# Attention's PV product with the output transposed, in a two-layer hybrid trunk

## The chip, the cores and the metric

One Trainium2 chip, all 8 cores, one program: cores 0 to 3 work on eight context sequences of 256 tokens each, cores 4 to 7 on one latent sequence of 2048 tokens each, so that every core has 2048 tokens. The cores exchange nothing. The metric is the device time of the slowest core in microseconds (us).

## What is computed

Each of two layers normalises x, projects it to the inputs of three branches (Fourier mixing, retention, grouped-query attention), multiplies each branch by a SiLU gate, merges them by sigmoid gates, projects the sum and adds it to x. The change touches the attention branch only: 8 query heads of width 64 in 2 groups that share a key and value head, blocks of 128 tokens, a window of one block to either side, 512 context tokens, and a sink logit for each head in the softmax's denominator.

```python
def softmax_with_sink(logits, sink):
    s = jnp.broadcast_to(sink.astype(F32)[:, :, None, None], logits.shape[:-1] + (1,))
    p = jax.nn.softmax(jnp.concatenate([logits, s], axis=-1), axis=-1)
    return p[..., :-1]
...
    loc = jnp.einsum('bnqkgd,bnskd->bnkgqs', qb, kb) * scale
    loc = jnp.where(valid[None, :, None, None], loc, -jnp.inf)
    ctx = jnp.einsum('bnqkgd,blkd->bnkgql', qb, k_ctx.astype(F32)) * scale
    p = softmax_with_sink(jnp.concatenate([loc, ctx], axis=-1), sink)
    o = (jnp.einsum('bnkgqs,bnskd->bnqkgd', p[..., :3 * blk], vb)
         + jnp.einsum('bnkgql,blkd->bnqkgd', p[..., 3 * blk:], v_ctx.astype(F32)))
```

## The kernel before

The kernel is written in the raw engine language with a small recording layer, `Sched`: every call of a helper (`mm`, `tr`, `act`, `tt` and so on) appends one instruction to its engine's queue in program order, and adds semaphore waits where tiles overlap. There is no scheduler: an engine's order is the order of the source. Since helpers record everything, most instructions carry a helper's line: L374 is a matmul (`mm`), L380 a transpose on PE (`tr`), L386 an ACT activation, L389 a tensor_tensor on DVE or POOL, L400 scalar_tensor_tensor, L403 a copy; L902 is the reciprocal of the attention block.

A layer runs its stages one after another: the Fourier branch, projections and rotary embedding, retention, the attention's projections (`aqT`, `akT`, kept transposed: head width on partitions, tokens along columns), attention, gates and merge, the output projection and the norm of the next layer. Activations wait in `hT` and `ybuf` (128 partitions, 8 slices, 2048 tokens). The buffer `arena` is shared by the stages. Scores, sums and transposes use PSUM's eight banks `ps[0]` to `ps[7]`.

Attention loops over 16 query blocks b, 2 groups g and 7 chunks ci of 128 keys: the block before (masked by `tprev`), the own one, the block behind (masked by `tnext`), and four of context. All cores run all chunks; a chunk that does not exist for a core gets a bias of -30000.

- `att_front` issues two score matmuls for a chunk, one for the head pairs on partitions 0 to 63 and one on 64 to 127, each 256 columns wide, into a pair of banks from the ring `apairs` (three pairs: 2, 4, 6). ACT takes exp of both into a tile `pt` of 128 keys by 512 columns (4 heads of 128 queries) from the ring `btr` of four. For ci = 0 and ci = 2 POOL multiplies the tile by the band's triangle.
- `att_back` issues PV for a chunk. For each of the 4 heads it loads 128 columns of `pt` as stationary operand and streams `Vaug[:, idx, g, :]` (or `vcx` for context), 64 columns of values and one of ones: the bank `ps[g]` collects for 128 queries 4 x 65 columns, the last of each 65 being the sum of the probabilities.
- After the seventh chunk DVE adds the exponential of the sink logit (`eskp`) to the 4 sums, takes 4 reciprocals per query, and multiplies the 4 x 64 columns into the tile `aotok` (queries on partitions). After the second group PE transposes `aotok` in four 128x128 pieces into a pair of `apairs`, and ACT copies them to `ybuf[:, 4:8, ...]`.
- The loop issues the front of a chunk, and the back of the chunk two places before it (LOOK = 2), also across groups and blocks. PE's order is therefore: scores of chunk i+2, PV of chunk i, scores of chunk i+3, and so on. `Vaug`, `vcx` and the ones in them are set once a layer, before retention.

Of the kernel before, what the change touches and what calls it, by code (L numbers as in the profile page):

```python
# [7 lines left out]
BF = mybir.dt.bfloat16  # L8
# [6 lines left out]
NT = 16  # L15
# [270 lines left out]
def build_nc(debug=False):  # L286
# [63 lines left out]
    aor = Ring([sb(f"aotok{i}", [128, 512], BF) for i in range(2)])  # L350
# [21 lines left out]
    def mm(out, lhsT, rhs, start=True, stop=True, signal=None, check_w=None, skip=False):  # L372
        kw = {"skip_group_check": True} if skip else {}
        S.op("pe", lambda e: e.matmul(out, lhsT, rhs, start=start, stop=stop, **kw),  # L374
             reads=[lhsT, rhs], writes=[out],
             signal=stop if signal is None else signal,
             check_w=start if check_w is None else check_w)
# [10 lines left out]
    def tt(eng, out, in0, in1, op):  # L388
        S.op(eng, lambda e: e.tensor_tensor(out, in0, in1, op), reads=[in0, in1], writes=[out])  # L389
# [84 lines left out]
    try:  # L474
# [65 lines left out]
        for l in range(DEPTH):  # L540
# [95 lines left out]
            Vaug = arena[:, 16384:18464].rearrange("p (t g e) -> p t g e", t=NT, g=2)  # L636
            vcx = arena[:, 18464:18984].rearrange("p (t g e) -> p t g e", t=4, g=2)
            kcx = arena[:, 18984:20008].rearrange("p (g s) -> p g s", g=2)
# [7 lines left out]
            RF = arena[:, 20008:20264].rearrange("p (m i) -> p m i", m=2)  # L646
            RB = arena[:, 20264:20520].rearrange("p (m i) -> p m i", m=2)
# [45 lines left out]
            S.op("pool", lambda e: e.memset(Vaug[:, :, :, 64:65], 1.0), writes=[Vaug[:, :, :, 64:65]])  # L693
            S.op("pool", lambda e: e.memset(vcx[:, :, :, 64:65], 1.0), writes=[vcx[:, :, :, 64:65]])
# [172 lines left out]
            aotoks = {}  # L867
# [21 lines left out]
            def att_back(b, g, ci, kind, idx, pt):  # L889
                ob = g  # L890
                vv = Vaug[:, idx, g, :] if kind == "loc" else vcx[:, idx, g, :]
                for j in range(4):
                    mm(ps[ob][:, j * 65:(j + 1) * 65], pt[:, j * 128:(j + 1) * 128], vv,
                       start=(ci == 0 and j == 0), stop=(ci == 6), signal=(ci == 6 and j == 3),
                       check_w=(ci == 0 and j == 0), skip=True)
                if ci < 6:
                    return
                aotok = aotoks[b]
                oa = ps[ob][:, 0:260].rearrange("p (j e) -> p j e", e=65)
                dg = den[:, g * 4:(g + 1) * 4]  # L900
                tt("dve", dg.unsqueeze(2), oa[:, :, 64:65], eskp[:, g, :].unsqueeze(2), ALU.add)
                S.op("dve", lambda e, dg=dg: e.reciprocal(dg, dg), reads=[dg], writes=[dg])  # L902
                tt("dve",
                   aotok[:, g * 256:(g + 1) * 256].rearrange("p (c q d) -> p q c d", c=2, q=2),
                   ps[ob][:, 0:260].rearrange("p (q c e) -> p q c e", q=2, c=2)[:, :, :, 0:64],
                   dg.rearrange("p (q c) -> p q c", q=2).unsqueeze(3).to_broadcast([128, 2, 2, 64]), ALU.mult)
                if g == 1:
                    bT = apairs.get()
                    for m in range(4):
                        tr(psbf[bT][:, m * 128:(m + 1) * 128], aotok[:, m * 128:(m + 1) * 128])  # L910
                    act(ybuf[:, 4:8, b * 128:(b + 1) * 128], psbf[bT][:, 0:512].rearrange("p (m t) -> p m t", m=4),
                        AF.Copy)

            for b in range(NT):
                aotoks[b] = aor.get()
# [245 lines left out]
```

How the kernel before makes its waits and increments, by code:

```python
        def emit(e, fn=fn, waits=waits, signal=signal, sem=sem):  # L191
            for s, v in waits:
                e.wait_ge(s, v)
            ins = fn(e)
            if signal:
                ins.then_inc(sem, 1)
# [21 lines left out]
        def emit(e, waits=waits, sem=sem, out=out, in_=in_, kw=kw):  # L218
            for s, v in waits:
                e.wait_ge(s, v)
            e.dma_start(out=out, in_=in_, **kw).then_inc(sem, 16)
# [16 lines left out]
        def emit(e, waits=waits):  # L238
            for s, v in waits:
                e.wait_ge(s, v)
```

## Time and profile before

| | us |
|---|---|
| median of 2 runs | 2356.84 |
| lowest and highest run | 2344.68, 2368.99 |
| the profiled execution | 2269.46 |
| its span on the slowest core | 2267.3 |
| spans of the eight cores | 2253.2 to 2267.3 |
| PE, POOL, DVE, ACT busy (share of the span) | 70%, 37%, 33%, 32% |

A busy share says how long an engine had an instruction in work, averaged over all stages. PE stands for matmuls, PEld for loads of the stationary operand. The granted clock is TensorE's: 1.00 is 2.4 GHz, 0.50 is 1.2 GHz. "Idle before" is the time for which an engine had nothing in work just ahead of a group's instructions, with what ended most of it. Matmuls overlap in the pipeline, so the durations of neighbours add up to more than the time that they take together.

### The profile page before, as it was taken

How to read it: one execution, taken by the hardware profiler on the slowest of the kernel's cores; microseconds unless marked ns; L12 is line 12 of the kernel's file. 1: busy time of each engine (PE TensorE's matmuls, PEld its weight loads, DVE VectorE, ACT ScalarE, POOL GpSimd, SP SyncE). 2: the span in 40 equal slices, each digit the busy share in tenths (PEclk: the TensorE clock that was granted, in tenths of full speed). 3: DMA queues.
4: the chain of work that ended last, by engine and by line, in shares of the span. 5: the costliest groups of instructions: out<-in, count | busy, mean ns of one | idle time of the engine just before them, and what ended most of it. 6: DMA issues, size and time to landing. Idle time of an engine off the chain costs nothing.

```text
span 2267.3 us, 28914 instructions; the slowest of 8 cores (2253.2 to 2267.3 us)
## 1 busy us (share of the span) xinstructions
PE 1587.7 (70%) x9016; PEld 765.5 (34%) x9016; DVE 757.5 (33%) x1255; ACT 716.0 (32%) x1303; POOL 845.7 (37%) x800
## 2 busy tenths in 40 slices
PE   4157793597777988887902679648777789888760
PEld 2022362243433433343401234423343344333320
DVE  0271157671111012221367306577211102222254
ACT  0430120247773322221422102122677632222230
POOL 2170042553332633332078203146433373333126
PEclk9558895585555999998955799758555599999885
DMA  9744320220006532212065551205000022221216
GB/s 146 220 116 158 151 55 18 25 27 1 1 1 82 91 52 28 28 22 37 1 211 197 135 199 37 57 8 75 1 2 1 10 38 38 28 29 19 37 39 230
DMA packets 129868, 150.39 MB, mean 66 GB/s; under 512 B 27044, under 2 KB 108836, under 8 KB 127672
## 3 DMA queue, kind: packets, MB, share of 16 engines
q0 software_dynamic: 93248, 63.97, 18.1%
q1 hardware_dynamic: 36472, 84.59, 11.5%
q8 instruction: 76, 1.25, 0.2%
q14 instruction: 72, 0.59, 0.1%
HBM read 172.65 MB, written 23.07 MB: 86 GB/s over the span
## 4 chain that ended last, share of the span: by engine, by line
PE 57%; DMA 14%; POOL 8%; DVE 8%; issue 8%; ACT 4%; SPq 0%; DVEq 0%; POOLq 0%; ACTq 0%
PE PS L374 56%; POOL bt L389 3%; DMA arena<-dftc 3%; ACT bt L386 2%; DMA xst<-x 2%; POOL hb L389 2%; POOL xst L389 2%; DMA ws<-w_in 2%; DVE bt L389 1%; DMA arena<-w_out 1%; DMA x1s<-xst 1%; PE PS L380 1%; DVE S L400 1%; DMA ws<-w_mod 1%; DVE bt L400 1%
## 5 line engine op out<-in xcount | busy, mean ns | idle before, releaser
L374 PE MATMUL PS<-hT,ws 128*128 128x512 bf16 x2816 | 680.5, 391 | 39.7 <-DMA ws<-w_in 39.7
L374 PE MATMUL PS<-arena 128*128 128x512 bf16 (+2 forms) x2112 | 444.4, 389 | 87.4 <-DMA arena<-dftc 50.2
L374 PEld LDWEIGHTS PS<-hT,ws 128*128 128x128 bf16 x2816 | 282.0, 100 | 395.3 <-issue 82.5
L386 ACT ACTIVATE bt<-PS 128x512 bf16<-128x512 f32 x336 | 200.3, 597 | 566.9 <-PE PS L374 557.4
L374 PE MATMUL PS<-arena,bt 128*128 128x65 bf16 (+2 forms) x2112 | 228.3, 245 | 180.0 <-DVE bt L389 115.4
L386 ACT ACTIVATE bt<-PS,ctab_sb 128x512 bf16<-128x512 f32 x448 | 293.1, 687 | 69.9 <-PE PS L374 69.0
L389 DVE TENSOR_TENSOR ft<-PS,bt 128x512 f32<-128x512 f32 x192 | 132.8, 691 | 495.4 <-PE PS L374 256.4
L374 PEld LDWEIGHTS PS<-arena 128*128 128x128 bf16 (+1 forms) x2112 | 160.7, 102 | 284.6 <-issue 132.4
L389 POOL TENSOR_TENSOR bt<-bt,btab_sb 128x512 bf16<-128x512 bf16 x128 | 148.1, 1157 | 259.1 <-ACT bt L386 259.0
L374 PEld LDWEIGHTS PS<-arena,bt 128*128 128x128 bf16 x2112 | 132.6, 120 | 308.1 <-issue 307.1
L389 POOL TENSOR_TENSOR ft<-bt,ropec_sb 128x512 f32<-128x512 bf16 x80 | 92.8, 1165 | 255.7 <-DVE small L394 205.1
L389 POOL TENSOR_TENSOR ft<-ft 128x512 f32<-128x512 f32 x64 | 81.0, 1265 | 265.2 <-DVE ft L389 265.2
L380 PE MATMUL PS<-btab_sb,hb 128*128 128x128 bf16 x256 | 37.4, 300 | 186.7 <-POOL hb L389 153.3
L374 PE MATMUL PS<-ybuf,arena 128*128 128x512 bf16 x512 | 144.1, 384 | 15.6 <-DMA arena<-w_pa 14.2
L389 POOL TENSOR_TENSOR xst<-xst,ft 128x512 f32<-128x512 f32 x64 | 82.0, 1300 | 169.3 <-DVE ft L400 151.3
L389 DVE TENSOR_TENSOR small<-PS,small 128x4 f32<-128x4 f32 x64 | 10.4, 162 | 348.2 <-PE PS L374 200.9
L389 POOL TENSOR_TENSOR hb<-ft,shbc 128x512 bf16<-128x512 f32 x64 | 105.3, 1681 | 46.0 <-DVE ft L400 46.0
L386 ACT ACTIVATE ybuf<-PS 128x256 bf16<-128x256 bf16 (+2 forms) x80 | 40.5, 506 | 228.0 <-PE PS L374 181.7
L389 POOL TENSOR_TENSOR arena<-ft 128x512 bf16<-128x512 f32 x64 | 80.9, 1265 | 61.5 <-DVE ft L389 61.5
L400 DVE SCALAR_TENSOR_TENSOR ft<-xst,stat,gvbc 128x512 f32<-128x512 f32 x64 | 100.8, 1647 | 5.1 <-ACT stat L386 2.7
L389 DVE TENSOR_TENSOR arena<-ft 128x512 bf16<-128x512 f32 x80 | 94.8, 1185 | 12.6 <-POOL ft L389 4.1
L400 DVE SCALAR_TENSOR_TENSOR ft<-ybuf,stat,ggbc 128x512 f32<-128x512 bf16 x64 | 80.4, 1307 | 45.0 <-POOL xst L389 41.0
(84 smaller groups left out, 1262.6 us busy)
## 6 DMA issues: line engine op xcount, KB each, us to landing
xst<-x SPq DMA_DIRECT2D x48, 512.0 KB, 4.9
ws<-w_in POOLq DMA_DIRECT2D x46, 512.0 KB, 7.2
arena<-dftc SPq DMA_DIRECT2D x8, 2048.0 KB, 8.3
arena<-dfts SPq DMA_DIRECT2D x8, 2048.0 KB, 12.8
xst<-x1s SPq DMA_DIRECT2D x32, 512.0 KB, 3.7
ws<-w_mod POOLq DMA_DIRECT2D x24, 512.0 KB, 8.5
x1s<-xst POOLq DMA_DIRECT2D x16, 512.0 KB, 4.0
y<-xst POOLq DMA_DIRECT2D x16, 512.0 KB, 3.6
```

The costliest lines, as they stand in the source:

```text
L374: S.op("pe", lambda e: e.matmul(out, lhsT, rhs, start=start, stop=stop, **kw), reads=[lhsT, rhs], writes=[out], signal=stop if signal is N ...
L380: S.op("pe", lambda e: e.transpose(out, in_, ident), reads=[in_, ident], writes=[out])
L386: S.op("act", lambda e: e.activation(out, in_, func, **kw), reads=rd, writes=wr)
L389: S.op(eng, lambda e: e.tensor_tensor(out, in0, in1, op), reads=[in0, in1], writes=[out])
L400: S.op(eng, lambda e: e.scalar_tensor_tensor(out, in0, scalar, in1, op0, op1), reads=rd, writes=[out])
```

## The change

PV is computed with the operands exchanged: `Vaug` is the stationary operand, and the tile `pt` with all its 512 columns is streamed in one matmul. The bank `ps[g]` then holds the output with head width on partitions 0 to 63 and (head, query) along 512 columns. `Vaug` and `vcx` have 64 columns of ones instead of one, so partitions 64 to 127 each hold the sum of the probabilities. DVE adds the sink to 64x512 of these sums, from partitions 64 to 127 into partitions 0 to 63 of a tile of the ring `ftr`, takes the reciprocal of 64x512, and multiplies twice 64x256 straight into `ybuf`. `aotok`, the transposes and ACT's copy are gone. `Vaug`, `vcx`, `kcx`, `RF` and `RB` get new places in `arena`, and the memsets of ones become larger.

```diff
-            Vaug = arena[:, 16384:18464].rearrange("p (t g e) -> p t g e", t=NT, g=2)
-            vcx = arena[:, 18464:18984].rearrange("p (t g e) -> p t g e", t=4, g=2)
+            Vaug = arena[:, 16384:20480].rearrange("p (t g e) -> p t g e", t=NT, g=2)
+            vcx = arena[:, 20480:21504].rearrange("p (t g e) -> p t g e", t=4, g=2)
...
-            S.op("pool", lambda e: e.memset(Vaug[:, :, :, 64:65], 1.0), writes=[Vaug[:, :, :, 64:65]])
-            S.op("pool", lambda e: e.memset(vcx[:, :, :, 64:65], 1.0), writes=[vcx[:, :, :, 64:65]])
+            S.op("pool", lambda e: e.memset(Vaug[:, :, :, 64:128], 1.0), writes=[Vaug[:, :, :, 64:128]])
+            S.op("pool", lambda e: e.memset(vcx[:, :, :, 64:128], 1.0), writes=[vcx[:, :, :, 64:128]])
...
-                for j in range(4):
-                    mm(ps[ob][:, j * 65:(j + 1) * 65], pt[:, j * 128:(j + 1) * 128], vv,
-                       start=(ci == 0 and j == 0), stop=(ci == 6), signal=(ci == 6 and j == 3),
-                       check_w=(ci == 0 and j == 0), skip=True)
+                mm(ps[ob][:, :], vv, pt[:], start=(ci == 0), stop=(ci == 6))
                 if ci < 6:
                     return
-                aotok = aotoks[b]
-                oa = ps[ob][:, 0:260].rearrange("p (j e) -> p j e", e=65)
-                dg = den[:, g * 4:(g + 1) * 4]
-                tt("dve", dg.unsqueeze(2), oa[:, :, 64:65], eskp[:, g, :].unsqueeze(2), ALU.add)
-                S.op("dve", lambda e, dg=dg: e.reciprocal(dg, dg), reads=[dg], writes=[dg])
-                tt("dve",
-                   aotok[:, g * 256:(g + 1) * 256].rearrange("p (c q d) -> p q c d", c=2, q=2),
-                   ps[ob][:, 0:260].rearrange("p (q c e) -> p q c e", q=2, c=2)[:, :, :, 0:64],
-                   dg.rearrange("p (q c) -> p q c", q=2).unsqueeze(3).to_broadcast([128, 2, 2, 64]), ALU.mult)
-                if g == 1:
-                    bT = apairs.get()
-                    for m in range(4):
-                        tr(psbf[bT][:, m * 128:(m + 1) * 128], aotok[:, m * 128:(m + 1) * 128])
-                    act(ybuf[:, 4:8, b * 128:(b + 1) * 128], psbf[bT][:, 0:512].rearrange("p (m t) -> p m t", m=4),
-                        AF.Copy)
+                rec = ftr.get()
+                tt("dve", rec[0:64, :].rearrange("p (j q) -> p j q", j=4),
+                   ps[ob][64:128, :].rearrange("p (j q) -> p j q", j=4),
+                   eskp[64:128, g, :].unsqueeze(2).to_broadcast([64, 4, 128]), ALU.add)
+                S.op("dve", lambda e, rec=rec: e.reciprocal(rec[0:64, :], rec[0:64, :]),
+                     reads=[rec[0:64, :]], writes=[rec[0:64, :]])
+                for par in range(2):
+                    tt("dve", ybuf[par * 64:(par + 1) * 64, 4 + 2 * g:6 + 2 * g, b * 128:(b + 1) * 128],
+                       ps[ob][0:64, par * 256:(par + 1) * 256].rearrange("p (c q) -> p c q", c=2),
+                       rec[0:64, par * 256:(par + 1) * 256].rearrange("p (c q) -> p c q", c=2), ALU.mult)
```

PE's order at the end of the first block of layer 0, before: score pairs (128x256, two to a chunk) and PV in turn, and behind the last PV of the block the four transposes of `aotok`.

```order
L374 MATMUL PS<-arena 128x256 x2
L374 MATMUL PS<-arena,bt 128x65 x4
L374 MATMUL PS<-arena 128x256 x2
L374 MATMUL PS<-arena,bt 128x65 x4
L380 MATMUL PS<-btab_sb,aotok 128x128 x4
L374 MATMUL PS<-arena 128x256 x2
L374 MATMUL PS<-arena,bt 128x65 x4
```

The same place after (the helper `mm` is now line 373):

```order
L373 MATMUL PS<-arena 128x256 x2
L373 MATMUL PS<-bt,arena 128x512
L373 MATMUL PS<-arena 128x256 x2
L373 MATMUL PS<-bt,arena 128x512
L373 MATMUL PS<-arena 128x256 x2
L373 MATMUL PS<-bt,arena 128x512
```

Each four PV matmuls have become one, and the transposes stand nowhere.

DVE's order at the start of layer 0's attention, before: the last addition of the rotary embedding (`arena<-ft`), then three small instructions for each group.

```order
L389 TENSOR_TENSOR arena<-ft 128x512
L389 TENSOR_TENSOR small<-PS,small 128x4
L902 RECIPROCAL small<-small 128x4
L389 TENSOR_TENSOR aotok<-PS,small 128x2x2x64
L389 TENSOR_TENSOR small<-PS,small 128x4
```

After, for each group (the reciprocal is now line 897):

```order
L388 TENSOR_TENSOR arena<-ft 128x512
L388 TENSOR_TENSOR ft<-PS,small 64x512
L897 RECIPROCAL ft<-ft 64x512
L388 TENSOR_TENSOR ybuf<-PS,ft 64x2x128 x2
L388 TENSOR_TENSOR ft<-PS,small 64x512
```

The steps stand in the same order; there are four of them instead of three, each with more columns.

## Rows read from the trace of the kernel before

**Rows 1.** The page's first line.

```profile
span 2267.3 us, 28914 instructions; the slowest of 8 cores (2253.2 to 2267.3 us)
```

**Rows 2.** Core 0, busy us of each engine by stretch, granted clock, DMA share, GB/s.

```profile
485.40:495.60 10.20, 7.68 (x38) 3.20 (x36) 9.57 (x13) 3.65 (x6) 7.03 (x6) 1.00 0.00 1
...
512.70:703.90 191.20, 146.97 (x1298) 75.62 (x1296) 22.91 (x90) 140.87 (x219) 67.62 (x59) 0.50 0.02 4
...
1806.40:1864.00 57.60, 57.60 (x261) 25.73 (x259) 0.00 (x0) 20.39 (x33) 38.85 (x35) 0.97 0.22 28
...
1597.00:1800.00 203.00, 154.84 (x1370) 79.39 (x1371) 25.52 (x96) 150.22 (x234) 73.40 (x64) 0.50 0.00 1
```

**Rows 3.** ACT's timeline, one block: start us, us, instruction [idle before].

```profile
650.98 0.60 ACT L386 ACTIVATE ybuf<-PS 128x512 bf16<-128x512 bf16 x1 [1.24 <-PE PS L380]
651.48 1.85 ACT L386 ACTIVATE bt<-PS,ctab_sb 128x512 bf16<-128x512 f32 x3
...
663.90 0.60 ACT L386 ACTIVATE ybuf<-PS 128x512 bf16<-128x512 bf16 x1 [1.24 <-PE PS L380]
```

**Rows 4.** PE's timeline, a stretch without stalls.

```profile
512.12 0.40 PE L374 MATMUL PS<-arena 64*128 64x256 bf16 x2
512.45 0.40 PE L374 MATMUL PS<-arena,bt 128*128 128x65 bf16 x4
512.78 0.40 PE L374 MATMUL PS<-arena 64*128 64x256 bf16 x2
```

**Rows 5.** Groups of instructions, 512.7 to 703.9: busy, mean ns | idle before.

```profile
L386 ACT ACTIVATE bt<-PS,ctab_sb 128x512 bf16<-128x512 f32 x204 | 133.4, 687 | 29.6 <-PE PS L374 29.3 <-ACT bt L386 0.3
L374 PE MATMUL PS<-arena,bt 128*128 128x65 bf16 x823 | 81.7, 241 | 28.9 <-POOL bt L389 28.6 <-ACT bt L386 0.3
L374 PE MATMUL PS<-arena 64*128 64x256 bf16 x406 | 80.1, 391 | 0.0
...
L380 PE MATMUL PS<-btab_sb,aotok 128*128 128x128 bf16 x60 | 11.6, 297 | 15.3 <-DVE aotok L389 15.3
```

**Rows 6.** PE's timeline in the merge, at either clock.

```profile
811.48 3.62 PE L374 MATMUL PS<-hT,ws 128*128 128x512 bf16 x8
814.89 1.06 PE L374 MATMUL PS<-ybuf,arena 128*128 128x512 bf16 x2
...
1004.92 1.89 PE L374 MATMUL PS<-hT,ws 128*128 128x512 bf16 x8
1006.64 1.03 PE L374 MATMUL PS<-ybuf,arena 128*128 128x512 bf16 x4
```

**Rows 7.** ACT's and POOL's timelines around one mask.

```profile
511.96 3.33 ACT L386 ACTIVATE bt<-PS,ctab_sb 128x512 bf16<-128x512 f32 x5 [1.08 <-PE PS L374]
...
514.11 1.15 POOL L389 TENSOR_TENSOR bt<-bt,btab_sb 128x512 bf16<-128x512 bf16 x1 [3.10 <-ACT bt L386]
```

**Rows 8.** DVE's timeline behind one group.

```profile
507.21 0.18 DVE L902 RECIPROCAL small<-small 128x4 f32<-128x4 f32 x1
507.49 0.42 DVE L389 TENSOR_TENSOR aotok<-PS,small 128x256 bf16<-128x256 f32 x1
```

**Rows 9.** Groups of DVE instructions, whole span: busy, mean ns | idle before.

```profile
L389 DVE TENSOR_TENSOR ft<-PS,bt 128x512 f32<-128x512 f32 x192 | 132.8, 691 | 495.4 <-PE PS L374 256.4 <-ACT bt L386 239.0
...
L902 DVE RECIPROCAL small<-small 128x4 f32<-128x4 f32 x64 | 11.3, 177 | 6.8 <-DVE small L389 0.3
L389 DVE TENSOR_TENSOR small<-PS,small 128x4 f32<-128x4 f32 x64 | 10.4, 162 | 348.2 <-PE PS L374 200.9 <-PE PS L380 147.3
```

**Rows 10.** POOL's timeline at the memsets of ones, layer 0.

```profile
312.58 0.26 POOL L693 MEMSET arena<- 128x32 bf16 x1
312.63 0.24 POOL L694 MEMSET arena<- 128x8 bf16 x1
```

**Rows 11.** DVE's and POOL's timelines where both work on SBUF.

```profile
493.69 1.14 DVE L389 TENSOR_TENSOR arena<-ft 128x512 bf16<-128x512 f32 x1
...
494.34 1.50 POOL L389 TENSOR_TENSOR bt<-bt,btab_sb 128x512 bf16<-128x512 bf16 x1
```

More of the change, by code:

```diff
@@ L349, in build_nc @@
     hbr = Ring([sb(f"hb{i}", [128, D], BF) for i in range(2)])
-    aor = Ring([sb(f"aotok{i}", [128, 512], BF) for i in range(2)])
     robr = Ring([sb(f"rob{i}", [128, 256], BF) for i in range(2)])
@@ L635, in build_nc @@
             SBin = arena[:, 12288:16384].rearrange("p (t m c) -> p t m c", t=NT, m=2)
-            Vaug = arena[:, 16384:18464].rearrange("p (t g e) -> p t g e", t=NT, g=2)
-            vcx = arena[:, 18464:18984].rearrange("p (t g e) -> p t g e", t=4, g=2)
-            kcx = arena[:, 18984:20008].rearrange("p (g s) -> p g s", g=2)
+            Vaug = arena[:, 16384:20480].rearrange("p (t g e) -> p t g e", t=NT, g=2)
+            vcx = arena[:, 20480:21504].rearrange("p (t g e) -> p t g e", t=4, g=2)
+            kcx = arena[:, 21504:22528].rearrange("p (g s) -> p g s", g=2)
             lgb = small[:, 0:8]
@@ L645, in build_nc @@
             gk = small[:, 40:104].rearrange("p (d m c) -> p d m c", d=2, m=2)
-            RF = arena[:, 20008:20264].rearrange("p (m i) -> p m i", m=2)
-            RB = arena[:, 20264:20520].rearrange("p (m i) -> p m i", m=2)
+            RF = arena[:, 22528:22784].rearrange("p (m i) -> p m i", m=2)
+            RB = arena[:, 22784:23040].rearrange("p (m i) -> p m i", m=2)
             S.dma("sp", lgb, ret_decay[l].partition_broadcast(128))
@@ L866, in build_nc @@
             apairs = Ring([2, 4, 6])
-            aotoks = {}
             pend = []
@@ L914, in build_nc @@
             for b in range(NT):
-                aotoks[b] = aor.get()
                 for g in range(2):
```

## The prediction

> **What bounds the kernel now.** I began with the page's first line: all eight cores lie between 2253.2 and 2267.3 us, so no single slow core has to be explained; I read core 0, the slowest [rows 1]. The profiled execution took 2269.46 us, of which 2.2 us lie outside the span. The change touches the attention stage alone, so the next view is busy time by stretch. In 512.7 to 703.9 us, nearly all of layer 0's attention, PE is busy 147.0 of 191.2 us, ACT 140.9, POOL 67.6, DVE 22.9, and the granted clock is 0.50, the 1.2 GHz level. The projections just before it run at 1.00 (2.4 GHz) and those behind layer 1's attention at 0.97. Layer 1's attention has the same shape: 154.8 of 203.0 us, clock 0.50 [rows 2]. PE does not use the whole stretch, and it is slow while it works.
>
> What paces it stands in ACT's timeline: from one copy into ybuf to the next (650.98 to 663.90) is 12.92 us, the time of one query block [rows 3]. With 16 blocks in 2 layers that makes 413 us, 18% of the span. A block is 14 chunks. Where nothing stalls, PE's timeline shows a chunk as two steps: a pair of score matmuls, 0.33 us later four PV matmuls, 0.33 us later the next pair (512.12, 512.45, 512.78): 0.66 us a chunk [rows 4]. ACT can go faster: its three exponentials behind the copy take 1.85 us with one of them 0.687 long, so (1.85-0.687)/2 = 0.58 us from start to start [rows 3, 5], against 0.66 where it follows PE (3.33 for five [rows 7]). So PE sets the pace, with three kinds of stall. Of the PV matmuls' idle time 28.6 us are put down to POOL, which multiplies the band mask into the first and third chunk of each group; 15.3 us go before the transposes, which wait for DVE's aotok [rows 5]. Over 191.2/12.92 = 14.8 blocks that is 1.93 and 1.03 us a block. The sum: 14 x 0.66 = 9.24, plus 1.93, plus 1.03, leaves 0.72 us for the four transposes and the turns into and out of them. DMA share in the stretch is 0.02: no transfer matters.
>
> **The change part by part.**
> 1. PV. Before, four matmuls of 65 columns with four weight loads; after, one of 512 columns with one load. At this clock 512 columns take 0.427 us: eight matmuls start at 811.48 and the next one at 814.89, 3.41/8 [rows 6]. Hence 65 columns take 0.054, four of them 0.217, and the 256 of a score pair 0.213 (its two matmuls lie side by side on 64 rows each). But both steps last 0.33 us: 0.115 us each goes into something that does not scale with columns. Back-to-back 512-column steps show nothing of it [rows 6], so I put it on the turn between a 64-row pair and a 128-row matmul, which the change keeps. The PV step is then bounded by 0.427 (the 0.115 was the four loads, and goes) and 0.542 (it is the turn, and stays). I take 0.542, since the score step, with no such chain of four loads, shows the same 0.115. A chunk is 0.324 + 0.542 = 0.866 us: 14 x 0.866 = 12.12 a block, +2.88.
> 2. The transposes (128 matmuls) go with their turns: -0.72 us a block. The wait for aotok goes: -1.03. ACT's copy (0.60 us) goes, and ACT has time to spare.
> 3. POOL's mask is late next. Counted from the start of the first score pair of a group: pair done at 0.391 (its duration [rows 5]), exponential from 0.50 to 1.19, POOL from 1.33 to 2.48 (1.15 long and 0.14 behind ACT: 511.96 + 2 x 0.66 + 0.69 = 513.97, POOL at 514.11 [rows 7]), PV possible at 2.59. PE without a stall would be there after three pairs and two PVs, 3 x 0.324 + 2 x 0.542 = 2.06. Stall 0.54. The third chunk's mask ends at 4.21, PV possible at 4.33, and PE arrives at 4.33: no stall, and no slack either. Two groups a block: 1.08 instead of 1.93, -0.85.
> 4. DVE. Before: 0.16, 0.18 and 0.42 us per group, 0.10 us apart [rows 8, 9]. After: one add of 64x512 from PSUM, a reciprocal of 64x512 in SBUF, two multiplies of 64x256 from PSUM. Partitions do not set such times, columns do: 512 columns from PSUM 0.691, 256 columns 0.42, 4 columns 0.16 [rows 8, 9]. The reciprocal of 512 columns stands nowhere. From below it has the slope of the adds, (691-162)/508 = 1.04 ns a column [rows 9]: 0.7 us. From above, all of the 15 ns by which it exceeds an add at 4 columns (177 against 162 [rows 9]) is slope, over three further columns 5 ns each, on top of 1.04: 6.25 ns x 511 + 0.16 = 3.35 us. I take 3.35, as the difference has no other cause that I can name. The Trainium skill ("VectorE: DVE Perf Modes", First, the fixed hardware budget) says that reciprocal is an iterated divide with a repeat count of 8; were every column eight times an add's, an estimate from that is 8 x 0.53, about 4.4 us, and the sum would stay as it is. The chain, with 0.11 us behind PE, is then 0.11 + 0.69 + 0.10 + 3.35 + 0.10 + 0.85 = 5.2 us a group, in a group period of 6.60. The PSUM bank that it reads is wanted again 7.6 us later (13.20 minus the 5.62 between a group's first and last PV). So it hides, up to a reciprocal of some 4.75 us, beyond which DVE sets the period.
> 5. The memsets of ones grow from 32 and 8 columns to 2048 and 512. 262 and 242 ns [rows 10] make 0.83 ns a column: +2.1 us on POOL, once a layer, at a place where POOL has only small casts to do and a ring of four buffers parts it from DVE and PE. Bounds 0 and 4 us in all, I take 0. After the last block DVE's chain of 5.2 us lies beside the next stage's matmuls, which read nothing of it at first; bounds 0 and 1 us, I take 0.
>
> On both queues the order moves nothing past anything else; SP and POOL issue the same DMAs.
>
> Sum per block: 9.24 + 1.93 + 1.03 + 0.72 = 12.92 before; 12.12 + 1.08 = 13.20 after: +0.28, over 32 blocks +9 us. 2269.5 + 9 = 2278.5, which is x1.004. The median of the runs shown, 2356.84, stands 87 us above the profiled execution, and no row tells where they are; I carry the ratio: 2356.84 x 1.004 = 2366. With PV at 0.427, a block is 14 x 0.751 + 2 x 0.77 = 12.06 (the POOL wait grows to 0.77 as PE comes earlier), -27 us: 2329. A measurement here tells about 2%, 47 us, from no change.
>
> **The rivals.**
> A. The clock rises. PE now streams 0.64 of 0.866 us where it streamed 0.43 of 0.66, and in the projections, where it streams without pause, the clock is 1.00 [rows 2]. For it speaks this denser work; against it that the turns and the POOL wait remain and that none of the 32 blocks before ran at 1.00. At 2.4 GHz 512 columns take 0.215 (eight matmuls from 1004.92 to 1006.64 [rows 6]), a chunk 0.107 + 0.213 + two turns of 0.055 to 0.115, at most 0.55, below ACT's 0.58. ACT then paces: 7 x 0.58 = 4.06, plus a gap of 1.04 behind the first mask and 0.19 behind the third (the second mask starts when POOL is free) = 5.3 a group, as long as DVE's chain. A block is 10.5, -2.4 x 32 = -77 us: 2356.84 x (1 - 77/2269.5) = 2277. The Trainium skill ("TensorE: Matmul & The Clock Gate", Part 1: The HAM clock gate) says that the half rate is the default and that activity releases it; by that rule this outcome would be the one, and rows 2 agree with it as far as they go. Where it rises in about half the blocks (the slower rate denser, the faster one sparser, so that it swings), it is -34 us: 2321.
> B. Slower: the reciprocal shuts POOL out of SBUF. DVE's additions of two SBUF operands and POOL's multiplications do hold each other up: such an addition took 1.14 us beside POOL's work, where one with an operand in PSUM takes 0.69; a mask of 1.15 took 1.50 between two of them [rows 7, 9, 11]. The new reciprocal reads and writes SBUF. Its place is the third chunk's mask: ready at 3.06, while a reciprocal of 3.35 us runs from 2.70 to 6.05. If POOL must wait for its end, PV comes at 7.32 instead of 4.33: +3.0 us in each of 64 groups, +191; with a reciprocal of 0.7 us +0.33, +21. It decides from the first 0.01 us of blocking, as there is no slack. Time 2356.84 x (2269.5+9+191)/2269.5 = 2565, or 2388. Against: it has one SBUF operand, and the small ones of before met no mask slowed by them (1.15 beside all [rows 7]). The Trainium skill ("SBUF — State Buffer", SBUF: two separate sides) calls the shared port pair an exclusive lock, taken by a DVE operation with two SBUF inputs or in a two-port mode; rows 11 agree on the two inputs, and no row shows a reciprocal this wide.
> C. The load chain was the 0.115: 2329, as above.
>
> **How the numbers follow.** Forecast (low clock, turn kept) 0.48; clock up in part 0.18; up throughout 0.14; C 0.09; B 0.11 (half of it at the long price). Faster by over 2%: all of "throughout" and half of "in part", 0.24 with rounding; slower by over 2%: 0.07 of B and 0.03 for the unnamed, 0.10; within 2%: 0.66. Range 2272 to 2392: from rival A to B's short price; left out are B's long price and what passes A. The likeliest case alone has 2355 to 2378.
>
> **What would show it.** Right: granted clock 0.50 in both attention stretches; PV matmuls 0.54 us before the next pair; a block of 13.2 us; stalls on POOL's mask near 1.1 us a block; a reciprocal near 3.35 us; masks still 1.15. Wrong: a clock of 1.00 there with ACT's exponentials 0.58 apart (A), a mask that ends only behind a reciprocal (B), pairs 0.43 behind a PV at 0.50 (C), or DVE as the releaser of PV matmuls.

## The result and the profile after

| | before | after |
|---|---|---|
| median, us | 2275.15 (10 runs) | 2287.32 (11 runs) |
| lowest and highest run | 2271.62, 2368.99 | 2280.10, 2401.51 |
| the profiled execution | 2269.46 | 2286.22 |
| its span, slowest core | 2267.3 | 2284.6 |

The ratio after to before is 1.0051 [1.0035, 1.0067]: half a per cent slower, well within the 2% that were called no change. The high runs of after (2401.51 and 2373.45) were executions in which one die ran at a lower clock than usual, and the two high ones of before, from which the prediction's median came, stand as far above the rest; ratios here and below leave such runs out, so they need not be the quotient of two medians.

The page of after begins with the slowest core, core 5, and has these groups (its two forms of matmul in attention, POOL's masks, the new reciprocal):

```profile
span 2284.6 us, 25969 instructions; the slowest of 8 cores (2267.0 to 2284.6 us)
...
L373 PE MATMUL PS<-bt,arena 128*128 128x512 bf16 x448 | 254.5, 569 | 48.6 <-DVE ft L388 27.9
...
L388 POOL TENSOR_TENSOR bt<-bt,btab_sb 128x512 bf16<-128x512 bf16 x128 | 147.8, 1154 | 262.4 <-ACT bt L385 262.4
L897 DVE RECIPROCAL ft<-ft 64x512 f32<-64x512 f32 x64 | 214.1, 3345 | 6.6
```

The 448 PV matmuls have replaced 1792, the reciprocal takes 3345 ns, and POOL's masks have stayed at 1154 ns beside it. "<-DVE ft L388" is a trap: it names the sink's addition as what the PV matmuls waited for. In the program the first PV of a group waits on two semaphores, one behind the other: POOL's, for the mask, and DVE's, for the bank `ps[g]`, whose last content DVE must have read. The chain that read it had ended about 2 us before the mask did (in the group below at 598.40, the mask at 600.50). The addition named works on the other bank; it only ends nearer to PV's start than the mask does, and a releaser is inferred from such ends.

Busy time by stretch, in the columns of [rows 2], of core 5: layer 0's attention, then two pieces of it.

```profile
512.70:701.80 189.10, 164.43 (x622) 42.66 (x622) 143.98 (x120) 137.12 (x206) 67.54 (x59) 0.61 0.01 2
575.50:589.20 13.70, 9.74 (x55) 3.45 (x54) 12.16 (x10) 10.42 (x18) 6.90 (x6) 1.00 0.00 1
589.20:619.90 30.70, 28.30 (x99) 6.74 (x98) 21.96 (x19) 22.47 (x34) 9.62 (x9) 0.50 0.00 1
```

Before, the whole stretch stood at 0.50 [rows 2]. Now the clock goes up and down within it: 1.00 in one piece, 0.50 in the next. How much of it runs at which level differs from core to core: core 3 (first line) stayed at 0.50, core 6 (second) had 0.68.

```profile
516.20:699.00 182.80, 166.09 (x571) 39.97 (x571) 132.63 (x109) 130.72 (x191) 63.14 (x56) 0.50 0.00 1
495.00:689.00 194.00, 162.93 (x658) 44.15 (x657) 150.04 (x122) 143.88 (x220) 72.99 (x64) 0.68 0.00 1
```

A group at the lower level, in PE's timeline of core 5. It answers to [rows 4]; one group reaches from the pair at 599.75 to the pair at 606.46, with three steps of it left out.

```profile
599.75 0.39 PE L373 MATMUL PS<-arena 64*128 64x256 bf16 x2
600.75 0.59 PE L373 MATMUL PS<-bt,arena 128*128 128x512 bf16 x1 [0.60 <-DVE ft L388]
601.26 0.39 PE L373 MATMUL PS<-arena 64*128 64x256 bf16 x2
601.59 0.61 PE L373 MATMUL PS<-bt,arena 128*128 128x512 bf16 x1
602.13 0.39 PE L373 MATMUL PS<-arena 64*128 64x256 bf16 x2
...
606.46 0.39 PE L373 MATMUL PS<-arena 64*128 64x256 bf16 x2
```

Pair to PV takes 0.33 us, PV to pair 0.54 (601.59 to 602.13), a chunk 0.87, a group 6.71, a block 13.42. The group's one stall stands at its first mask: 1.00 us from the pair to the PV instead of 0.33. The mask is POOL's at 599.35:

```profile
599.35 1.15 POOL L388 TENSOR_TENSOR bt<-bt,btab_sb 128x512 bf16<-128x512 bf16 x1 [3.83 <-ACT bt L385]
601.08 1.15 POOL L388 TENSOR_TENSOR bt<-bt,btab_sb 128x512 bf16<-128x512 bf16 x1 [0.58 <-ACT bt L385]
```

It ends at 600.50, and the PV starts 0.25 us behind it. Before, a mask from 639.19 to 640.34 was followed by its PV at 640.48, 0.14 behind. The second mask ends at 602.23, and its PV (602.46) is not late.

The 0.25 us is the second semaphore. In the packed trace PE's queue takes up POOL's semaphore at 600.53 and DVE's at 600.64, and loads `Vaug` at 600.72. In layer 0's first block DVE has no chain behind it on either bank, so the first PV of each of its two groups waits on POOL alone, with the same operands, and starts 0.15 us behind its mask (502.67 + 1.15 = 503.82):

```profile
502.67 1.15 POOL L388 TENSOR_TENSOR bt<-bt,btab_sb 128x512 bf16<-128x512 bf16 x1 [3.72 <-ACT bt L385]
503.97 0.59 PE L373 MATMUL PS<-bt,arena 128*128 128x512 bf16 x1 [0.49 <-POOL bt L388]
```

Over all cores, the PVs of after that were held by a mask started 0.145 us behind its end in the median where they wait on POOL alone (73 of them), and 0.251 behind where they wait on both (466). The kernel before has 0.145 throughout: there PE's transposes have already waited for DVE, and the recorder leaves out a wait that an earlier one covers. So taking out the transposes put a second wait of 0.106 us into each group.

DVE in the same group:

```profile
599.93 0.69 DVE L388 TENSOR_TENSOR ft<-PS,small 64x512 f32<-64x512 f32 x1 [1.53 <-PE PS L373]
600.72 3.35 DVE L897 RECIPROCAL ft<-ft 64x512 f32<-64x512 f32 x1
604.17 0.94 DVE L388 TENSOR_TENSOR ybuf<-PS,ft 64x256 bf16<-64x256 f32 x2
606.64 0.69 DVE L388 TENSOR_TENSOR ft<-PS,small 64x512 f32<-64x512 f32 x1 [1.53 <-PE PS L373]
```

From 599.93 to 605.11 it works 5.2 us, and then waits 1.53 us for the next group. The second mask of POOL ran from 601.08 in the middle of the reciprocal and took 1.15 us, as ever.

At the upper level, ACT's timeline of core 5:

```profile
578.25 4.15 ACT L385 ACTIVATE bt<-PS,ctab_sb 128x512 bf16<-128x512 f32 x7 [1.06 <-PE PS L373]
583.49 4.15 ACT L385 ACTIVATE bt<-PS,ctab_sb 128x512 bf16<-128x512 f32 x7 [1.08 <-PE PS L373]
```

Seven exponentials without a pause and one gap of 1.08: a group takes 5.24 us, a block 10.48, against 13.42 at the lower level and 12.92 before at that level [rows 3].

**Where the time went.** I measured each layer's attention on each core from the start of its first exponential to the start of its last. The mean over the cores, both layers together, was 411.5 us before and is 416.4 now: +5. It was even before (411 to 412) and is scattered now: 404 to 425. In layer 0, core 3 took 214.9 us, with 2.3 us of it at 1.00, core 6 took 198.4 with 73.7 at 1.00. A core on which the clock doesn't rise pays +9 us a layer, one on which it often rises gains 7. The rest of the span has a mean of 1858 instead of 1849 us. Of these 9, 6 lie behind layer 1's attention, and half of them have a place. The gates' second group of matmuls goes into the bank that DVE's last chain still reads, so PE stands still until that chain is done. In PE's and DVE's timelines of core 5:

```profile
1813.34 2.50 PE L373 MATMUL PS<-hT,ws 128*128 128x512 bf16 x8
1817.90 0.94 DVE L388 TENSOR_TENSOR ybuf<-PS,ft 64x256 bf16<-64x256 f32 x2
1818.98 3.57 PE L373 MATMUL PS<-hT,ws 128*128 128x512 bf16 x8 [3.14 <-DVE ybuf L388]
```

All eight cores have this wait, 2.0 to 3.7 us long, 3.1 in the mean; before none has it, and without the reciprocal it is 0.25 us at most. In layer 0 other work lies between the two stages, and the wait is not there. The other 3 us behind layer 1's attention and the 3 before it (the larger memsets among them) are in one execution and not separated from its scatter. The slowest of eight cores that differ among themselves makes the metric: the spans now spread over 17.6 us instead of 14.1, and in the other runs behind the ratio over 20 to 46.

### The profile page after: what moved, and what is told of

Read it like the earlier page. It is cut to its first block, busy times and chain, and to the rows that moved or that the text cites. A ratio compares the mean times of both kernels' runs of the same rounds, so it can differ in the third digit from the quotient of the medians.

```text
span 2284.6 us, 25969 instructions; the slowest of 8 cores (2267.0 to 2284.6 us)
## 1 busy us (share of the span) xinstructions
PE 1634.8 (72%) x7544; PEld 693.5 (30%) x7544; DVE 1019.7 (45%) x1319; ACT 708.5 (31%) x1271; POOL 848.0 (37%) x800
## 4 chain that ended last, share of the span: by engine, by line
PE 60%; DMA 15%; DVE 8%; issue 7%; POOL 6%; ACT 3%; SPq 0%; DVEq 0%; POOLq 0%; ACTq 0%
PE PS L373 59%; DMA arena<-dftc 3%; DVE ft L388 2%; DMA xst<-x 2%; POOL hb L388 2%; DMA ws<-w_in 2%; POOL xst L388 2%; DMA arena<-w_pc 1%; DVE bt L388 1%; DMA arena<-w_out 1%; POOL bt L388 1%; ACT bt L385 1%; DMA xst<-x1s 1%; DMA x1s<-xst 1%; DVE S L399 1%
## 5 line engine op out<-in xcount | busy, mean ns | idle before, releaser
L373 PE MATMUL PS<-arena 128*128 128x512 bf16 (+2 forms) x2112 | 437.6, 382 | 87.4 <-DMA arena<-dftc 50.5
L388 DVE TENSOR_TENSOR ft<-PS,bt 128x512 f32<-128x512 f32 x192 | 132.8, 692 | 501.3 <-PE PS L373 281.2
L385 ACT ACTIVATE bt<-PS,ctab_sb 128x512 bf16<-128x512 f32 x448 | 301.5, 688 | 118.1 <-PE PS L373 117.4
L373 PE MATMUL PS<-bt,arena 128*128 128x512 bf16 x448 | 254.5, 569 | 48.6 <-DVE ft L388 27.9
L388 POOL TENSOR_TENSOR bt<-bt,btab_sb 128x512 bf16<-128x512 bf16 x128 | 147.8, 1154 | 262.4 <-ACT bt L385 262.4
L897 DVE RECIPROCAL ft<-ft 64x512 f32<-64x512 f32 x64 | 214.1, 3345 | 6.6
L388 POOL TENSOR_TENSOR ft<-bt,ropec_sb 128x512 f32<-128x512 bf16 x80 | 92.4, 1158 | 257.7 <-DVE small L393 205.9
L388 POOL TENSOR_TENSOR ft<-ft 128x512 f32<-128x512 f32 x64 | 80.9, 1264 | 270.0 <-DVE ft L388 270.0
L388 POOL TENSOR_TENSOR xst<-xst,ft 128x512 f32<-128x512 f32 x64 | 82.0, 1301 | 174.1 <-DVE ft L399 151.5
L373 PE MATMUL PS<-arena,bt 128*128 128x128 bf16 (+1 forms) x320 | 50.5, 266 | 116.9 <-DVE bt L388 116.2
L388 POOL TENSOR_TENSOR hb<-ft,shbc 128x512 bf16<-128x512 f32 x64 | 104.7, 1671 | 48.0 <-DVE ft L399 48.0
L388 POOL TENSOR_TENSOR arena<-ft 128x512 bf16<-128x512 f32 x64 | 81.0, 1265 | 65.1 <-DVE ft L388 65.1
L388 DVE TENSOR_TENSOR arena<-ft 128x512 bf16<-128x512 f32 x80 | 95.2, 1190 | 13.0 <-POOL ft L388 4.3
L388 POOL TENSOR_TENSOR ybuf<-ybuf,bt 128x512 bf16<-128x512 bf16 x64 | 73.8, 1153 | 47.9 <-ACT bt L385 47.6
```

The source lines that it names most:

```text
L385: S.op("act", lambda e: e.activation(out, in_, func, **kw), reads=rd, writes=wr)
L897: S.op("dve", lambda e, rec=rec: e.reciprocal(rec[0:64, :], rec[0:64, :]), reads=[rec[0:64, :]], writes=[rec[0:64, :]])
```

## The experiments

Nine kernels were run, each in three rounds beside the kernel before. "Att" is the mean over the cores of the two attention stages, as above.

| kernel | ratio | att, us | clock in 520 to 640, slowest core |
|---|---|---|---|
| after | 1.0051 [1.0035, 1.0067] | 416.4 | 0.60 |
| before, PV with 128 columns | 1.0244 [1.0218, 1.0271] | 467.1 | 0.54 |
| before, no transposes | 0.9790 [0.9767, 0.9814] | 366.6 | 0.50 |
| after, score matmuls at full height | 0.9807 [0.9775, 0.9838] | 337.6 | 1.00 |
| after, a useless matmul per chunk | 0.9809 [0.9775, 0.9844] | 365.3 | 1.00 |
| after, no reciprocal | 1.0039 [1.0023, 1.0054] | 418.9 | 0.59 |
| after, LOOK = 3 | 0.9829 [0.9805, 0.9853] | 357.2 | 0.71 |
| before, LOOK = 3 | 0.9763 [0.9738, 0.9788] | 356.0 | 0.50 |
| before, full height, LOOK = 3 | 0.9626 [0.9578, 0.9675] | 308.5 | 0.98 |
| before, useless matmul, LOOK = 3 | 0.9712 [0.9647, 0.9778] | 341.5 | 0.86 |

### The two halves of the change, each alone

The first kernel streams in the kernel before as many columns as the changed one does, but keeps four loads of the stationary operand and the transposes:

```diff
-                    mm(ps[ob][:, j * 65:(j + 1) * 65], pt[:, j * 128:(j + 1) * 128], vv,
+                    mm(ps[ob][:, j * 128:(j + 1) * 128], pt[:, j * 128:(j + 1) * 128], vv,
```

(`Vaug` and `vcx` get 64 columns of ones, as in the change.)

> The kernel before, with only the width of PV's streamed operand changed: Vaug has 128 columns instead of 65, still four loads of the probabilities and four matmuls a chunk; transposes, aotok and the small DVE steps stay. My theory (streamed columns at 1.2 GHz are the cost, the four loads are none): a chunk goes from 0.66 to 0.86 us as in the changed kernel, the mask stalls shrink from 1.9 to about 1.3 us a block, the rest stays: a block of 15.0 us, ratio to before 1.030. Rival (the four separate loads set the old PV step, columns are free up to there): chunk about 0.70, ratio 1.005 or less.

Measured: 1.0244 [1.0218, 1.0271]. PE's timeline of its slowest core:

```profile
560.21 0.40 PE L374 MATMUL PS<-arena 64*128 64x256 bf16 x2
560.54 0.61 PE L374 MATMUL PS<-arena,bt 128*128 128x128 bf16 x4
561.08 0.40 PE L374 MATMUL PS<-arena 64*128 64x256 bf16 x2
```

0.33 and 0.54 us again, a block of 14.97 (from one copy into `ybuf` at 569.45 to the next at 584.42). With four loads the step is as long as with one. So the 0.115 us that does not scale with columns is not the load chain, and the loads that the change saves were worth nothing: its price is the streamed columns, 512 instead of 260. The ratio is below the expected 1.030 because the clock rises here as well, in part: attention's mean is 467.1 us, with 0.52 to 0.63 by core and layer.

The second takes only the transposes away. DVE writes its product straight into `ybuf`, so this kernel leaves the transposition out.

```diff
-                   aotok[:, g * 256:(g + 1) * 256].rearrange("p (c q d) -> p q c d", c=2, q=2),
+                   ybuf[:, 4 + 2 * g:6 + 2 * g, b * 128:(b + 1) * 128].rearrange("p c (q d) -> p q c d", q=2),
...
-                if g == 1:
-                    bT = apairs.get()
-                    for m in range(4):
-                        tr(psbf[bT][:, m * 128:(m + 1) * 128], aotok[:, m * 128:(m + 1) * 128])
-                    act(ybuf[:, 4:8, b * 128:(b + 1) * 128], psbf[bT][:, 0:512].rearrange("p (m t) -> p m t", m=4),
-                        AF.Copy)
```

> The kernel before without the transposes and without ACT's copy; DVE writes its product straight into ybuf, where it lies in the wrong layout (left out: the transposition). My theory: the block loses 1.03 us of waiting for aotok and 0.72 us of transposes and turns, 12.92 to 11.15 us, ratio 0.975. Rival (the waits for the mask grow into the gap): at most 0.7 us a block gained, ratio 0.990.

Measured: 0.9790 [0.9767, 0.9814]. ACT's timeline, two groups from 582.61:

```profile
582.61 4.65 ACT L386 ACTIVATE bt<-PS,ctab_sb 128x512 bf16<-128x512 f32 x7 [1.02 <-PE PS L374]
588.29 4.67 ACT L386 ACTIVATE bt<-PS,ctab_sb 128x512 bf16<-128x512 f32 x7 [1.03 <-PE PS L374]
593.98 4.66 ACT L386 ACTIVATE bt<-PS,ctab_sb 128x512 bf16<-128x512 f32 x7 [1.02 <-PE PS L374]
```

Most blocks are 11.37 us long (582.61 to 593.98), some up to 0.3 longer. That is 1.55 less than before, where I had booked 0.72 + 1.03 = 1.75. The groups of instructions from 520 to 680 us show that the masks take no smaller part:

```profile
L374 PE MATMUL PS<-arena,bt 128*128 128x65 bf16 x785 | 78.2, 241 | 29.1 <-POOL bt L389 28.1 <-DVE ybuf L389 1.0
```

PE waits 29.1 us in 160/11.42 = 14.0 blocks (11.42 is the mean of eight of them), 2.08 a block instead of [rows 5]'s 1.93. This kernel has the second semaphore wait as well: 474 of its PVs that a mask held wait on POOL and DVE and start 0.251 us behind it, and 43 wait on POOL alone and start 0.145 behind. Two groups make 2 x 0.106 = 0.21 us a block, about the 0.20 that is missing. The two halves added give +0.3%, one taking 2.1% and the other costing 2.4%, against +0.5% measured for both.

### What hides and what doesn't: the reciprocal

```diff
-                S.op("dve", lambda e, rec=rec: e.reciprocal(rec[0:64, :], rec[0:64, :]),
-                     reads=[rec[0:64, :]], writes=[rec[0:64, :]])
```

The kernel multiplies by the sum instead of dividing by it.

> The changed kernel without the 64 reciprocals (left out: the division; the outputs are multiplied by the sums instead). My theory (DVE's chain of 5.2 us lies beside everything at either clock, PE and the mask pace the block): a group stays at 6.71 us at 1.2 GHz and at 5.24 at 2.4, ratio to the kernel before 1.005, within the scatter of the changed kernel. Rival (the 3.35 us hold the PSUM bank or POOL): a group of 6.5 us or less, ratio 0.995 or less.

Measured: 1.0039 [1.0023, 1.0054], beside after's 1.0051 [1.0035, 1.0067]; the intervals overlap. Within attention DVE's 214 us of reciprocals (64 of 3.345 us) cost nothing that this shows: its mean is 418.9 us, 2.5 more than in after, with the clock up about as rarely. Behind layer 1's attention they do cost something: PE's stop of 3.1 us at the gates is gone, as PE's timeline of core 4 shows, and the rest of the span is 8 us shorter than in after, of which that stop is the part that has a place. The two differences nearly cancel in the ratio.

```profile
1824.04 8.13 PE L373 MATMUL PS<-hT,ws 128*128 128x512 bf16 x30
```

The wait at the first mask is there as well, without a reciprocal anywhere, in PE's timeline:

```profile
570.17 0.59 PE L373 MATMUL PS<-bt,arena 128*128 128x512 bf16 x1 [0.60 <-DVE ft L388]
```

### Whether the clock is what decides

If it is, the changed kernel must gain both by less turning and by more work. For the first, the score matmuls were brought to full height: each head pair gets keys with zeros on the other pair's 64 partitions, so that all matmuls of the stage use 128 rows and none turns between heights. (A pair then streams 2 x 256 columns one behind the other instead of 256 side by side, so this edit also adds streaming; it does not tell the two apart.)

```diff
-                        kk = akT[pr, g, idx * 128:(idx + 1) * 128]
+                        kk = akz[:, par, g, idx * 128:(idx + 1) * 128]
...
-                    mm(ps[bnk + par][:, 0:256], kk, aqT[pr, 2 * g:2 * g + 2, b * 128:(b + 1) * 128],
+                    mm(ps[bnk + par][:, 0:256], kk, aqT[:, 2 * g:2 * g + 2, b * 128:(b + 1) * 128],
```

> The changed kernel with score matmuls of full height: keys of each head pair are padded with zeros on the other 64 partitions, so both score matmuls use 128 rows and run one behind the other (2 x 256 columns); the result is the same. My theory (0.115 us a step is the turn between 64-row and 128-row matmuls, and the clock is low because PE pauses at the turns and at the mask): the turns vanish, a chunk is 0.854 us at 1.2 GHz with PE streaming all of it, the clock rises to 1.00 for nearly the whole stage, ACT and DVE pace it: a block of 10.5 us, ratio to before 0.966. Rival (the 0.115 us is the release of each step, whatever its height, and the clock stays): a chunk of 1.08 us, a block of 15.2 us, ratio 1.032.

Measured: 0.9807 [0.9775, 0.9838]. On core 5 the windows, on core 0 PE's timeline:

```profile
520.00:640.00 120.00, 88.16 (x483) 37.67 (x483) 111.39 (x92) 95.33 (x161) 52.17 (x47) 1.00 0.00 1
```

```profile
562.10 0.38 PE L373 MATMUL PS<-bt,arena 128*128 128x512 bf16 x1 [1.38 <-POOL bt L388]
562.32 0.38 PE L373 MATMUL PS<-arena 128*128 128x256 bf16 x2
562.54 0.38 PE L373 MATMUL PS<-bt,arena 128*128 128x512 bf16 x1
562.75 0.38 PE L373 MATMUL PS<-arena 128*128 128x256 bf16 x2
```

The clock is 1.00 throughout, and every step takes 0.22 us: 512 columns take that at 2.4 GHz [rows 6], so nothing is left for a turn. In the changed kernel the same steps at 1.00 are 0.32 (PV to pair, 579.16 to 579.48) and 0.22 (pair to PV, 579.70), where 256 columns would take 0.11: the turn costs 0.11 us at either level, about as much at 2.4 GHz as at 1.2. Attention fell by 74 us against before, as far as forecast. The whole fell by less: the other stages have a mean of 1880.5 us instead of 1849. Nearly all of that lies ahead of the two attention stages (+16 and +15), where the zeros are prepared and where I had allowed almost nothing.

For the second, one more matmul with no use was put ahead of each score pair:

```diff
                 bnk = apairs.get()
+                mm(ps[bnk][:, 256:512], ident, aqT[:, 2 * g:2 * g + 2, b * 128:(b + 1) * 128])
```

> The changed kernel with one useless matmul of 128 rows and 256 columns ahead of each score pair, into columns of the bank that nobody reads; 448 matmuls more, turns unchanged. My theory (the clock follows what PE does, and the changed kernel lies just at the edge): PE's low-clock chunk would be 1.08 us, but the clock rises to 1.00 nearly throughout, a chunk then takes about 0.55 us on PE, ACT and DVE pace it, a block of 10.5 us, ratio to before 0.966 although work was added. Rival (the clock stays low or flips as before): 14 x 0.213 = 3.0 us a block more less the mask stalls, about 15 us, ratio 1.03.

Measured: 0.9809 [0.9775, 0.9844]. PE has 448 matmuls more, and the kernel is 2.4% faster than without them. The windows of its slowest core (core 4), and ACT's timeline of core 0:

```profile
520.00:640.00 120.00, 95.26 (x582) 31.41 (x594) 103.89 (x86) 96.26 (x149) 49.78 (x44) 1.00 0.00 1
```

```profile
561.84 4.57 ACT L385 ACTIVATE bt<-PS,ctab_sb 128x512 bf16<-128x512 f32 x7 [1.05 <-PE PS L373]
567.46 4.57 ACT L385 ACTIVATE bt<-PS,ctab_sb 128x512 bf16<-128x512 f32 x7 [1.05 <-PE PS L373]
```

Attention's mean is 365.3 us, 46 less than before; I had expected 77. A group takes 5.62 us, not the 5.24 of ACT's pace: the turns stay, and with the added columns PE paces the chunk at 0.64 (PE's starts at 562.32, 562.55, 562.75 and 562.97: PV, useless matmul, pair, PV). The Trainium skill ("TensorE: Matmul & The Clock Gate", Part 1: The HAM clock gate) says that the half rate is the default and that activity releases it; this run agrees, with 1.00 where after had 0.50 to 0.68.

### Taking the mask's wait away

With `LOOK = 3` each PV comes one chunk later, so that a mask has time to end. In the changed kernel:

```diff
-            LOOK = 2
+            LOOK = 3
```

> The changed kernel with PV three chunks behind its scores instead of two. My theory: the wait for the first mask (0.6 us a group) is covered, PE paces a group at 7 x 0.864 = 6.05 us at the low clock, and with that pause gone the clock is at 1.00 for more than half of the stage, where DVE's chain paces 5.3 us a group: ratio to the kernel before between 0.967 and 0.982. Rival (the clock stays as in the changed kernel, 15% of the stage): a block of 12.0 us, -0.9 x 32 = -29 us, 0.987. Second rival (the wait moves elsewhere, the ring of four tiles): 1.00.

Measured: 0.9829 [0.9805, 0.9853]. ACT's timeline at the lower level (core 3):

```profile
570.03 0.69 ACT L385 ACTIVATE bt<-PS,ctab_sb 128x512 bf16<-128x512 f32 x1 [0.18 <-PE PS L373]
...
576.10 0.69 ACT L385 ACTIVATE bt<-PS,ctab_sb 128x512 bf16<-128x512 f32 x1 [0.18 <-PE PS L373]
```

Seven chunks take 6.07 us, 7 x 0.866 = 6.06 by the prediction's own chunk: the chunk was sized rightly, and the 0.64 us that a group of after has on top is the mask's. The clock rose in part, to 0.71 in core 3's window, and the ratio lies just above the expected 0.967 to 0.982.

The same in the kernel before:

> The kernel before with PV three chunks behind its scores, nothing else. My theory: 1.93 us a block of waiting for masks go, the wait for aotok and the transposes stay, the clock stays at 0.50: a block of 11.0 us, -1.9 x 32 = -62 us, ratio 0.973; it beats the changed kernel without touching PV. Rival (PE is not what paces, ACT or the banks take over): above 0.985.

Measured: 0.9763 [0.9738, 0.9788], faster than the changed kernel with the same edit. ACT's timeline:

```profile
589.58 0.60 ACT L386 ACTIVATE ybuf<-PS 128x512 bf16<-128x512 bf16 x1 [1.24 <-PE PS L380]
...
600.73 0.60 ACT L386 ACTIVATE ybuf<-PS 128x512 bf16<-128x512 bf16 x1 [1.24 <-PE PS L380]
```

A block is 11.15 us at a clock of 0.50. That is 1.77 less than before, of 1.93 that PE had waited on masks.

### Both together, without the change

The kernel before, with scores at full height (zeros now made by ACT) and LOOK = 3:

> The kernel before (65 columns, transposes) with score matmuls of full height on zero-padded keys and PV three chunks behind its scores; the padding's zeros are written by ACT in the projections' shadow. Result unchanged. My theory: no turns, no mask wait, so the clock rises to 1.00 and ACT paces: 14 x 0.58 + 0.5 for its copy and up to 1 us around the transposes, 9.6 us a block, -3.3 x 32 = -106 us, less 5 us a layer for the padding: ratio 0.958. Rival (the sparse streams of 65 columns leave the clock at 0.50): a chunk of 0.213 x 2 + 0.217 = 0.64 us at best, a block of 10.7 us, ratio 0.975.

Measured: 0.9626 [0.9578, 0.9675], the lowest ratio of all. Its windows and ACT's timeline:

```profile
520.00:640.00 120.00, 86.17 (x1086) 63.50 (x1086) 18.38 (x72) 108.88 (x186) 57.56 (x50) 0.98 0.01 2
```

```profile
560.17 0.60 ACT L386 ACTIVATE ybuf<-PS 128x512 bf16<-128x512 bf16 x1 [0.50 <-PE PS L380]
...
569.85 0.60 ACT L386 ACTIVATE ybuf<-PS 128x512 bf16<-128x512 bf16 x1 [0.51 <-PE PS L380]
```

A block is 9.68 us, with the transposes still in it. Preparing the zeros cost some 16 and 8 us ahead of the two stages, more than the 5 that I had put there.

The kernel before with the useless matmul and LOOK = 3:

> The kernel before with PV three chunks behind its scores and one useless matmul of 128 rows and 256 columns ahead of each score pair; keys unpadded, result unchanged. My theory: at 1.2 GHz a chunk would be 0.66 + 0.21 = 0.87 us, a block 13.9 us, but the added streaming brings the clock to 1.00, where a chunk is 0.54 us on PE and ACT paces as on the padded kernel: 9.7 us a block, without the padding's cost ahead of the stage: ratio 0.955. Rival (65-column streams plus turns leave too little even so): a block of 13.9 us at 0.50, ratio 1.01.

Measured: 0.9712 [0.9647, 0.9778], less than expected.

```profile
520.00:640.00 120.00, 100.95 (x1101) 52.10 (x1099) 16.84 (x66) 99.18 (x163) 49.99 (x44) 0.86 0.01 2
```

The clock rose, but not throughout, and with cores between 328 and 349 us in attention. Where it is 1.00 a block takes 10.19 us (copies at 604.22 and 614.41). The expectation had the clock up everywhere. What makes it swing here and hold in the changed kernel with the same matmul these runs don't say; PV's 65-column matmuls, each behind a load of its own, the transposes and `LOOK` = 3 instead of 2 all lie between the two.

## Why the prediction was right and wrong

**The ratio was right, the number in microseconds was not.** The working ended at +9 us on the profiled execution, 2278.5, or x1.004. Measured is 1.0051 [1.0035, 1.0067], the profiled execution 2286.22. The step that failed is "I carry the ratio: 2356.84 x 1.004 = 2366". Ten runs of the kernel before have a median of 2275.15, and the profiled execution's 2269.46 lies by it. The same ratio on 2275.15 would have given 2284, against 2287.32 measured. The two first runs, which no row of the profile accounted for, were the odd ones. The range 2272 to 2392 holds 2287, but only because it reached down to rival A. Behind the right ratio stand three errors that partly cancel, told below: the masks' stalls were sized too small, the clock was put too low, and the end of DVE's chain was taken at nothing.

**PV at 0.542 us, turn kept: right.** 0.54 in after, and 0.54 with four loads as well. Rival C (0.427, 2329 us) is refuted by both: at a clock of 0.50 no pair followed its PV by 0.43.

**The transposes: the sign right, the size not.** Alone they give 1.55 us a block and not 1.75. The prediction let both terms fall away without asking what else the transposes did: their wait for DVE had stood in for one at each group's first PV, and the 0.21 us a block of that second wait is about what is missing.

**The mask's stall: the place right, the size too small.** One stall a group, at the first mask, none at the third chunk's: as worked out. But it is 6.71 - 6.06 = 0.65 us, not 0.54, since PV starts 0.25 us behind the mask's end where the working allowed 0.11 and the kernel before had 0.14; the second semaphore wait is the 0.11 between these two. So a block at the lower level is 13.42, not 13.20, and the sum there +0.50 x 32 = +16 us instead of +9.

**The clock: wrong for most cores.** "Granted clock 0.50 in both attention stretches" held on core 3 in layer 0, not in general: core 6 had 0.68 there and core 5 0.61. That is rival A's milder form, to which I had given 0.18. It did not bring its 34 us, since it rose for less than half of the time: of the +16 at the lower level it gave back 11, which leaves +5. On the profiled execution the cores' mean rose by 14 us, 5 in attention and 9 outside it, and the ratio of all runs makes it +12. That this lies near the forecast +9 was luck in part: the mask's error (+7) and the clock's (-11) went against each other, and what attention then fell short of came in at places that the sum had at nothing. Rival A's sizes were right: 5.24 us a group at 1.00 (5.3), and in the experiment that brings the clock up throughout attention falls by 74 us (77). What the page of the Trainium skill named above states spoke for this rival more than I allowed; the trace of before, with 0.50 in all blocks, could not show how near the edge the denser stream would come.

**The reciprocal: right in size, and covered but for the last one.** 3345 ns against 3.35 us from 15 ns of difference at 4 columns. That close a hit had luck in it: the same 15 ns spread over all four columns instead of three would have given 2.6 us. The sum took DVE's last chain at 0 ("the next stage's matmuls, which read nothing of it at first; bounds 0 and 1 us"). They read nothing of it, but the second group of them needs its PSUM bank: 3.1 us of standing still in the mean of the cores, outside those bounds. The estimate from the Trainium skill ("VectorE: DVE Perf Modes", First, the fixed hardware budget) was 4.4; the measurement decides. Rival B, POOL shut out by it, is refuted by the masks at 1154 ns, one of them wholly within a reciprocal. The rule of the Trainium skill ("SBUF — State Buffer", SBUF: two separate sides), which lets only two SBUF inputs or a two-port mode shut POOL out, agrees with that. Taking the reciprocal away changed nothing that the ratio can tell.

**The memsets: hidden.** 1.82 and 0.54 us for 2048 and 512 columns, +1.9 us in layer 0 against +2.1 worked out. Nothing waits for them that a run shows.

**Left open.** In after's profiled execution 6 of the 9 us outside attention have no cause that a run shows. Nor do the runs show why one core spends 74 us of layer 0's attention at 1.00 and another 2.

## What to carry to other kernels

Count a matmul's step in streamed columns plus turns between 64-row and 128-row matmuls, not in instructions: swapping operands saved three loads of four and four transposes, and paid for them with twice the columns. When an instruction goes, ask what its waits had covered for those behind it, and when a chain hides beside a stage, ask which bank the next stage takes first. Before forecasting at a clock of 0.50, price the change at 1.00 too: here the same instructions take 10.5 or 13.4 us a block, more than any single edit is worth, and two edits that only add work or uniformity (useless matmuls, zero-padded keys) won 2.4% each on the changed kernel. Where two early runs and the profiled execution disagree by 4%, forecast the ratio, and put the absolute number on the profiled execution.

## What the runs showed that was not expected

- Work without use made the kernel faster: 448 more matmuls, ratio 0.9809 against 1.0051 without them, by a clock of 1.00 instead of 0.50 to 0.68.
- A stage can swing between the two levels, and cores with the same program then differ: 404 to 425 us in attention, where before all lay between 411 and 412.
- The turn between a 64-row pair and a 128-row matmul costs about 0.11 us at 1.2 and at 2.4 GHz, and is gone when both have the same height.
- A second semaphore to wait on costs PE 0.106 us, though what it stands for was done 2 us before: 0.251 us from a mask's end to its PV with two, 0.145 with one.
- A reciprocal of 512 columns takes 3345 ns on 64 partitions, some 6.2 ns a column beyond the one of 4 columns (177 ns), and holds up no POOL multiplication beside it (1154 ns).
